# Merge stage of a hybrid attention and convolution layer: the last of four token chunks is split into two of 256 tokens

## The diff under test

The chunks become a table `MCH` of offsets and widths: three of 512 tokens and two of 256. A G of the last two computes 256 columns. The list `UNITS` spreads the W of the chunk before evenly over the eight G (four, or two for a chunk of 256), and two W stand at its end. `NORM_BEHIND` says behind which G's sigmoids a tile is normalised on ScalarE. The core of the diff:

```diff
+MCH = [(0, 512), (512, 512), (1024, 512), (1536, 256), (1792, 256)]
+TILE_CHUNK = [n for n, (_, w) in enumerate(MCH) for _ in range(w // 128)]
 UNITS = []
-for _n in range(4):
+for _n in range(5):
+    _tiles = [t for t in range(16) if TILE_CHUNK[t] == _n - 1]
     for _i in range(8):
         UNITS.append(("G", 8 * _n + _i))
-        if _i % 2 and _n:
-            UNITS.append(("W", 4 * (_n - 1) + _i // 2))
-UNITS += [("W", t) for t in range(12, 16)]
+        if _tiles and (_i + 1) % (8 // len(_tiles)) == 0:
+            UNITS.append(("W", _tiles[(_i + 1) * len(_tiles) // 8 - 1]))
+UNITS += [("W", t) for t in range(16) if TILE_CHUNK[t] == 4]
+
+NORM_BEHIND = {}
+for _p, (_what, _t) in enumerate(UNITS):
+    if _what == "W":
+        _g = [m for w, m in UNITS[_p:] if w == "G"]
+        NORM_BEHIND.setdefault(_g[0] if _g else -1, []).append(_t)
...
     def gbank(m, t):
-        return dbank(FIRST["G", m] + t)
+        return dbank(FIRST["G", m] + t)[:, :MCH[m // 8][1]]
...
-                    act.activation(out=dst[m % 2][:], in_=gbank(m, t), func=AF.Sigmoid).then_inc(s_sig, 1)
-                if m % 2 == 0 and m >= 10:
-                    norm_tile((m - 10) // 2)
-        for t in range(11, 16):
+                    w = MCH[m // 8][1]
+                    act.activation(out=dst[m % 2][:, :w], in_=gbank(m, t), func=AF.Sigmoid).then_inc(s_sig, 1)
+                for tile in NORM_BEHIND.get(m, []):
+                    norm_tile(tile)
+        for t in NORM_BEHIND[-1]:
...
                 n, i = divmod(m, 8)
+                c0, w = MCH[n]
...
-                                            rhs=hxT[:, kc, n * 512:(n + 1) * 512], start=(kc == 0), stop=(kc == 7))
+                                            rhs=hxT[:, kc, c0:c0 + w], start=(kc == 0), stop=(kc == 7))
...
-                                            rhs=src[:, j, n * 512:(n + 1) * 512], start=(j == 0), stop=(j == 3))
+                                            rhs=src[:, j, c0:c0 + w], start=(j == 0), stop=(j == 3))
...
-                n = m // 4
+                n = TILE_CHUNK[m]
+                at = m * 128 - MCH[n][0]
...
-                        ins = pe.matmul(wbank(m, hf), lhsT=merged[n % 2][:, kc, (m % 4) * 128:(m % 4 + 1) * 128],
+                        ins = pe.matmul(wbank(m, hf), lhsT=merged[n % 2][:, kc, at:at + 128],
...
-                s = m % 2
+                s, w = m % 2, MCH[n][1]
...
-                    dve.tensor_tensor(out=gate[s][:], in0=gbank(m, t), in1=gate[s][:], op=ALU.mult).then_inc(s_mrg, 1)
+                    dve.tensor_tensor(out=gate[s][:, :w], in0=gbank(m, t), in1=gate[s][:, :w],
+                                      op=ALU.mult).then_inc(s_mrg, 1)
                 dve.wait_ge(s_mrg, 3 * m + 2)
                 if n >= 2 and i == 0:
-                    dve.wait_ge(s_ymm, 4 * (n - 1))
-                dve.tensor_tensor(out=merged[n % 2][:, i, :], in0=sgc[s][:], in1=sgl[s][:], op=ALU.add).then_inc(s_mrg, 1)
+                    dve.wait_ge(s_ymm, MCH[n - 1][0] // 128)
+                dve.tensor_tensor(out=merged[n % 2][:, i, :w], in0=sgc[s][:, :w], in1=sgl[s][:, :w], op=ALU.add).then_inc(s_mrg, 1)
```

## What the kernel has to compute

```python
def _mixer_out(parts, att, conv_w, w_out_conv, w_out_mla, w_o):
    xc, bc, cc, gc, _, _, _, gm, g_conv, g_mla = parts
    y_conv = (jax.nn.silu(gc) * bc * _short_conv(cc * xc, conv_w)) @ w_out_conv
    y_mla = (jax.nn.silu(gm) * att.reshape(att.shape[:2] + (D_MLA,))) @ w_out_mla
    merged = jax.nn.sigmoid(g_conv) * y_conv + jax.nn.sigmoid(g_mla) * y_mla
    return merged @ w_o
...
    x_new = _layer_norm(DEEPNORM_ALPHA * x + gate_x[:, None, :] * y_x, ln_g, ln_b)
```

## Baseline

| | |
|---|---|
| time, median of 3 runs | 778.49 us (778.16 to 779.89) |
| time of the profiled execution | 778.52 us |
| its span on the slowest core (the others) | 777.5 us (773.8 to 777.5) |
| TensorE matmul busy | 710.2 us, 91% |
| VectorE, ScalarE, GpSimd busy | 53%, 53%, 20% |
| gate products L1046, 512 matmuls | 115.7 us busy |
| branch products L1053, 256 matmuls | 65.7 us busy |
| projection L1065, 256 matmuls | 57.2 us busy |

### Its profile

One profiled execution on the slowest core, in us unless ns is written; L12 is line 12 of the kernel. 1 busy time (PEld: TensorE's weight loads), 2 busy tenths in 40 slices (PEclk: granted clock), 3 DMA queues, 4 the chain that ended last, 5 costly groups with the idle time before them and its releaser, 6 DMA issues.

```text
span 777.5 us, 10536 instructions; the slowest of 8 cores (773.8 to 777.5 us)
## 1 busy us (share of the span) xinstructions
PE 710.2 (91%) x3147; PEld 284.9 (37%) x3147; DVE 409.9 (53%) x446; ACT 414.1 (53%) x514; POOL 154.4 (20%) x124
## 2 busy tenths in 40 slices
PE   3575887999999999999999999999999999999990
PEld 0131332333333333333344444444444444444440
DVE  0141775466566665465554536655335565655675
ACT  1143645999999999999964233212222132232311
POOL 1045420000000000000013323380002132232346
PEclk9997999999999999999999999999999999999995
DMA  8979550011111211100026664442100122211232
GB/s 248 342 218 287 168 159 1 14 42 43 47 40 49 68 42 48 42 14 21 14 96 244 242 234 172 157 143 76 60 1 32 78 82 82 82 68 68 82 109 108
DMA packets 23112, 80.16 MB, mean 103 GB/s; under 512 B 2833, under 2 KB 5393, under 8 KB 20882
## 3 DMA queue, kind: packets, MB, share of 16 engines
q1 hardware_dynamic: 23058, 79.48, 31.5%
HBM read 64.52 MB, written 8.39 MB: 94 GB/s over the span
## 4 chain that ended last, share of the span: by engine, by line
PE 83%; DMA 5%; POOL 3%; DVE 2%; issue 2%; ACT 2%; SPq 2%; DVEq 0%; ACTq 0%; POOLq 0%
PE pb L786 18%; PE pb L842 18%; PE pb L761 16%; PE pb L1046 14%; PE pb L1053 7%; PE pb L1065 5%; DMA xst<-x_t 5%; PE pb L525 2%; PE pb L584 2%; DVE kT L658 1%; POOL mv L1008 1%; POOL rr L1010 1%; ACT rr L1015 1%; POOL hxT L391 1%; SPq L310 1%
## 5 line engine op out<-in xcount | busy, mean ns | idle before, releaser
L746 ACT ACTIVATE pt<-pb 128x1024 bf16<-128x1024 f32 x288 | 264.1, 1356 | 6.7 <-PE pb L761 6.7
L761 PE MATMUL pb<-qT,kT 128*128 128x512 bf16 x576 | 170.5, 378 | 2.2 <-DVE qT L676 2.2
L786 PE MATMUL pb<-pt,Vaug 128*128 128x512 bf16 x576 | 170.4, 377 | 0.4 <-ACT pt L746 0.4
L799 DVE RECIPROCAL rden<-pb 64x512 f32<-64x512 f32 x32 | 107.4, 3355 | 93.6 <-PE pb L786 93.5
L842 PE MATMUL pb<-hxT,wbf 128*128 128x512 bf16 x640 | 138.5, 379 | 0.0
L1046 PE MATMUL pb<-hxT,wgt 128*128 128x512 bf16 x512 | 115.7, 379 | 1.9 <-DVE ycv L949 1.9
L842 PEld LDWEIGHTS pb<-hxT,wbf 128*128 128x128 bf16 x640 | 62.6, 98 | 75.8 <-issue 0.5
L761 PEld LDWEIGHTS pb<-qT,kT 128*128 128x128 bf16 x576 | 55.2, 96 | 71.2 <-issue 2.7
L786 PEld LDWEIGHTS pb<-pt,Vaug 128*128 128x128 bf16 x576 | 37.0, 96 | 103.7 <-issue 103.4
L1027 ACT ACTIVATE sgc<-pb 128x512 f32<-128x512 f32 x32 | 19.1, 597 | 104.2 <-PE pb L1046 103.4
L1046 PEld LDWEIGHTS pb<-hxT,wgt 128*128 128x128 bf16 x512 | 50.0, 98 | 62.5 <-issue 2.3
(11 more groups left out here) (94 smaller groups left out, 605.4 us busy)
## 6 DMA issues: line engine op xcount, KB each, us to landing
wst<-w_blk SPq DMA_DIRECT2D x40, 512.0 KB, 4.2
wa<-w_ada SPq DMA_DIRECT2D x8, 1024.0 KB, 16.9
xst<-x_t SPq DMA_DIRECT2D x8, 1024.0 KB, 11.1
wst<-x SPq DMA_DIRECT2D x16, 512.0 KB, 3.3
out<-rr SPq DMA_DIRECT2D x16, 512.0 KB, 2.6
wst<-w_ada SPq DMA_DIRECT2D x8, 512.0 KB, 4.1
rdsw<-rden SPq DMA_DIRECT2D x32, 128.0 KB, 2.2
wst<-w_o SPq DMA_DIRECT2D x8, 512.0 KB, 3.9
```

The lines of the kernel that those rows point to most:

```text
L746: act.activation(out=pt[i % 4][:], in_=Sps[i % 3][:], func=AF.Exp, scale=SM_SCALE).then_inc(s_exp, 1)
L761: ins = pe.matmul(Sps[i % 3][:, j * 512:(j + 1) * 512], lhsT=kT[:, h, kt * 128:(kt + 1) * 128], rhs=qT[:, qc, h, :], start=True, stop=True)
L786: ins = pe.matmul(accp[:, hh * 512:(hh + 1) * 512], lhsT=Vaug[:, kt, vbase:vbase + 128], rhs=pt[i % 4][:, j * 512:(j + 1) * 512], start=(k ...
L799: dve.reciprocal(out=rden[r][drow, :], in_=acc[drow, :]).then_inc(s_ad, 1)
```

## Forecast, written ahead of the run

The last stage was taken as bound by TensorE until its products end, then by a loop between GpSimd and ScalarE. Sum: 778.5 - 3.65 + 0.5 = 775.3 us, range 773.8 to 779.0.

## Timing with the edit

Run time stayed within half a per cent, down by 0.34%.

| | before | with the change |
|---|---|---|
| time, median of 10 runs | 779.38 us | 776.72 us |
| ratio, 95% interval | | 0.9966 (0.9956 to 0.9975) |
| time of the profiled execution | 778.52 us | 776.71 us |
| its span on the slowest core (the others) | 777.5 us (773.8 to 777.5) | 775.6 us (770.5 to 775.6) |
| last product's end on TensorE to the span's end | 19.35 us | 15.53 us |

The kernel became 2.66 us faster, or by the interval 2.0 to 3.4 us.

What follows compares the result with a forecast made beforehand.

Steps and rivals of the forecast that it cites:

- the forecast's sum: Whole kernel: 778.5 - 3.65 + 0.5 = 775.3 us.
- What bounds the end: Last projection tiles: a GpSimd and ScalarE loop starts one every 5.28 us, while TensorE delivers one every 3.45 us.
- What the change takes away: Run of tiles at the end: three tiles instead of five, taking 3.65 us off the end.
- two periods of lag: Final run: each tile after the first puts the end 1.83 us further behind the products; two such delays go.
- What the change adds: Last 512 tokens: 192 gate and branch matmuls become 384 of 256 columns, costing 0.5 us.
- The way to a slower kernel: 256-column matmuls: weight load not quite hidden, step 125 ns, 6.5 us on top, 781.4 us; slower by over 0.2%: chance 0.11.
- No new stall: Two gate units with a tile, about 8.7 us on TensorE, leave VectorE and ScalarE room, if narrowly.

## Looking back

### Why the prediction was right

It forecast 775.3 us, 3.2 us faster; measured were 776.72 us and 2.66 us, interval 2.0 to 3.4. Most of the difference in the absolute time is the kernel before itself, whose median was 778.49 us in three runs and 779.38 us in ten. The merge stage, which is all that the change touches, shows the forecast's sum more closely: from its first gate matmul to the end it took 240.44 us before and 237.28 us with the change (means of eight cores that agree within 0.2 us), 3.16 us less. The main cause is that two tiles fewer run one behind the other at the end, which took 3.63 us off.

- *What bounds the end.* The forecast was that a loop of GpSimd's power, ScalarE's scaling and GpSimd's addition paces the last tiles at 5.28 us, while TensorE delivers one every 3.45 us. That was right. With GpSimd's power moved ahead of the addition, and nothing else changed, the kernel before took 777.42 in place of 779.69 us (ratio 0.9967, 0.9953 to 0.9981), and the period fell to 4.3 us, which is VectorE's work for a tile. VectorE looks nearly full in the last stretch of the kernel before, with 5.28 us for a tile as well, because its last step takes 2.26 us there in place of 1.27; the reordering undid that too. But VectorE was not what paced it, as the timeline of the kernel before shows:

```profile
750.81 2.35 POOL L1010 TENSOR_TENSOR rr<-rr,lnb 128x1024 f32<-128x1024 f32 x1 [1.44 <-ACT rr L1015]
...
751.90 0.15 DVE L1100 TENSOR_SCALAR mv<-mv 128x1 f32<-128x1 f32 x1
...
753.11 1.53 POOL L1008 TENSOR_TENSOR mv<-mv,consts 128x1 f32<-128x1 f32 x1
...
767.79 2.26 DVE L1101 SCALAR_TENSOR_TENSOR rr<-rr,mv,gate_bc 128x1024 f32<-128x1024 f32 x1
768.92 1.53 POOL L1008 TENSOR_TENSOR mv<-mv,consts 128x1 f32<-128x1 f32 x1
770.60 1.15 ACT L1015 ACTIVATE rr<-rr,mv 128x1024 f32<-128x1024 f32 x1 [4.12 <-POOL mv L1008]
771.89 2.34 POOL L1010 TENSOR_TENSOR rr<-rr,lnb 128x1024 f32<-128x1024 f32 x1 [1.44 <-ACT rr L1015]
```

  The power has its input from VectorE at 752.05 us (751.90 + 0.15) and starts 1.06 us later, when GpSimd's own addition ends (750.81 + 2.35 = 753.16, by the rough spans of GpSimd). And for the last tile the way from the power to the end of the addition takes 774.23 - 768.92 = 5.31 us although VectorE has nothing left to do from 770.05 us on.
- *What the change takes away.* The forecast was two periods of lag, 2 x 1.83 = 3.65 us. This is the main cause of the gain. From the last product's end to the start of the last power, 10.77 us passed before (758.15 to 768.92) and 7.14 us with the change (760.07 to 767.21): 3.63 us less. With one tile more put back behind the last gate unit, four in the run in place of three, and all else as in the changed kernel, the stretch from the last product to the end was 17.4 us, between the changed kernel's 15.5 and the 19.4 us of before; the stage was 1.80 us longer than the changed kernel's, and the time was 778.40 us. With GpSimd's power moved ahead in both kernels, so that the period is 4.3 us, the split shortened the stage by 1.35 us in place of 3.16.
- *What the change adds.* The forecast was 0.5 us for 192 more matmuls. The half unit takes 2.62 us against 5.18 us for a whole one, so eight pairs cost 8 x (2 x 2.62 - 5.18) = 0.48 us. On all eight cores the last product ends 221.65 us behind the stage's first gate matmul, against 221.17 us before: 0.48 us. (The 2 ns for each added matmul, named in the forecast without a row, would make 0.4 us; by the steps measured it is 2 x 109.2 - 215.8, about 2.5 ns.) With the second chunk split and the last one whole, only this cost was left: the stage was 0.48 us longer than before, and the kernel took 780.63 us, ratio to before 1.0004 (0.9994 to 1.0014), an interval that holds this cost and also none.
- *The way to a slower kernel* was that the 98 ns weight load might not hide under a 256-column matmul, with a step of 125 ns. It did not come: the step is 109 ns, with no idle time before these matmuls. The Trainium skill, page "TensorE: Matmul & The Clock Gate", section "Back-to-back issue gap", gives N/2.4 + 2.5 ns at the higher clock for what it calls the isolated gap, an estimate of 109.2 ns at 256 columns and 215.8 ns at 512. The trace agrees at both widths, 109 and 215.8 ns, there in long back-to-back runs, at a granted clock of 1.00 in these stretches. The sustained 131 ns that the same section states for 512 columns does not show here.
- *No new stall.* A pair of half units with a projection takes 8.69 us on TensorE (690.36 to 699.05), which is 2 x 2.62 + 3.45; nothing waits in between, and over the whole stage TensorE lost no more than the 0.48 us above. That held.

The sum is -3.63 + 0.48 = -3.15 us, which is what the stage lost, 3.16 us. The measured time lies 0.5 us from it and the interval holds it. In the profiled executions the stage shows the whole sum, so this rest need not lie in it: the time counts from the program's start, and the profiled cores begin the merge stage at different times (533.2 to 538.4 us with the change, 533.4 to 537.0 before), the slowest one 1.44 us later with the change. How much of this the medians of the times hold is not shown.

### What to carry to other kernels

Where a stage ends with a run of items, compare the producer's period with the period of what follows it: each item behind the first costs the difference, and so the number of items in the run counts, not their total work. An earlier item of the run can be hidden behind other work of the producer if the inputs it needs are cut finer, and the price of the finer cut can be read off the steps of the instructions that become smaller. An engine that looks full in the last stretch need not be the pacing one; look for an in-order engine that appears twice in the loop, and try it in another order first.

### What the runs showed that had not been expected

VectorE's operations with two inputs in SBUF stretch while GpSimd's addition runs. Timeline of the changed kernel:

```profile
697.00 2.35 POOL L1020 TENSOR_TENSOR rr<-rr,lnb 128x1024 f32<-128x1024 f32 x1 [1.44 <-ACT rr L1025]
...
698.08 1.54 DVE L1096 TENSOR_TENSOR merged<-sgc,sgl 128x256 bf16<-128x256 f32 x1
...
749.11 0.43 DVE L1096 TENSOR_TENSOR merged<-sgc,sgl 128x256 bf16<-128x256 f32 x1
...
756.51 1.27 DVE L1115 SCALAR_TENSOR_TENSOR rr<-rr,mv,gate_bc 128x1024 f32<-128x1024 f32 x1
...
759.64 2.34 POOL L1020 TENSOR_TENSOR rr<-rr,lnb 128x1024 f32<-128x1024 f32 x1 [1.44 <-ACT rr L1025]
...
760.80 2.26 DVE L1115 SCALAR_TENSOR_TENSOR rr<-rr,mv,gate_bc 128x1024 f32<-128x1024 f32 x1
```

Beside GpSimd's addition (L1020) the 256-wide merge addition takes 1.54 us, and 0.43 us without it; the last step of a tile takes 2.26 us, and 1.27 us without it. The stretched ones end 0.27 to 1.08 us after GpSimd's addition ends (699.35 and 761.98). With GpSimd's power moved ahead of its addition, the addition falls beside VectorE's first step of the next tile, whose second input lies in PSUM; that step keeps its 1.22 us, and the last step its 1.27 us. The Trainium skill, page "SBUF — State Buffer", section "Who interferes with whom", says that a VectorE instruction with two SBUF inputs contends with a GpSimd instruction that reads SBUF, and that one with at most one, outside the two-port performance modes, does not; these durations agree. No run here changed this contention alone, so its share of the time is open. It did not set the pace of the last tiles in the changed kernel: there the power (761.93) starts only when GpSimd's own addition ends (759.64 + 2.34 = 761.98, by the rough spans of GpSimd), 1.05 us after VectorE has delivered its input (760.88).
